# Second block: a chunk's own products ahead of portions, functions and loads moved, the final norm joined to the down products

**Trace summary.** One profiled execution on the slowest core, in us unless ns is written; L12 is line 12 of the kernel. 1 busy time (PEld: TensorE's weight loads), 2 busy tenths in 40 slices (PEclk: granted clock), 3 DMA queues, 4 the chain that ended last, 5 costly groups with the idle time before them and its releaser, 6 DMA issues. The chain is left out here.

```text
span 3425.0 us, 39059 instructions
## 1 busy us (share of the span) xinstructions
PE 3193.0 (93%) x15380; PEld 2467.0 (72%) x15380; DVE 1891.8 (55%) x2871; ACT 1214.3 (35%) x1871; POOL 672.1 (20%) x640
## 2 busy tenths in 40 slices
PE   7999999999999999999998888988787999999996
PEld 4476577777887788888886776664475878888775
DVE  5536756663153744444668253454755385655557
ACT  2324743332222533333324322631301253333444
POOL 3101000001100345440010001010000035554442
PEclk7999999999999999999999999997898999999998
DMA  5431021113242322227672133044233132323864
GB/s 229 185 123 50 3 79 40 39 41 130 99 151 99 117 83 83 84 71 286 242 270 78 53 98 111 14 141 124 83 106 140 54 115 99 117 99 105 294 209 163
DMA packets 129501, 402.91 MB, mean 118 GB/s; under 512 B 16263, under 2 KB 33671, under 8 KB 115112
## 3 DMA queue, kind: packets, MB, share of 16 engines
q1 hardware_dynamic: 88024, 267.32, 22.5%
q0 software_dynamic: 24640, 124.68, 9.6%
q10 hardware_dynamic: 16656, 8.42, 1.2%
HBM read 318.98 MB, written 81.40 MB: 117 GB/s over the span
## 5 line engine op out<-in xcount | busy, mean ns | idle before, releaser
L2423 POOL TENSOR_TENSOR quad_raw<-quad_raw 128x512 f32<-128x512 f32 x160 | 233.5, 1460 | 130.1 <-DMA quad_raw<-in_w_gu 123.8
L2555 PE MATMUL banks<-block_t_high,quad_low 128*128 128x512 f32 x608 | 236.6, 389 | 0.0
L2708 ACT ACTIVATE quad_partial<-banks 128x512 f32<-128x512 f32 x160 | 95.7, 598 | 248.0 <-PE banks L2555 237.5
L2555 PE MATMUL banks<-block_b_high,quad_low 128*128 128x512 f32 x456 | 177.5, 389 | 0.0
L2554 PE MATMUL banks<-block_t_low,quad_high_b 128*128 128x512 f32 x456 | 177.4, 389 | 0.0
L2553 PE MATMUL banks<-block_t_high,quad_high_b 128*128 128x512 f32 x456 | 177.4, 389 | 0.0
L2056 DVE SCALAR_TENSOR_TENSOR x<-x,work,banks 128x128 f32<-128x128 f32 x320 | 111.3, 348 | 97.2 <-PE banks L1823 75.2
L3569 PE MATMUL banks<-mix_high,ring_parts 128*128 128x512 f32 x320 | 134.8, 421 | 13.9 <-ACT work L3628 6.1
L2794 DVE TENSOR_TENSOR quad_gated<-banks,quad_partial 128x512 f32<-128x512 f32 x40 | 27.7, 692 | 216.9 <-PE banks L2555 210.2
L2899 PE MATMUL banks<-hidden_high,pair_high 128*128 128x512 f32 x352 | 138.0, 392 | 1.9 <-DVE x L2958 1.9
L2901 PE MATMUL banks<-hidden_high,pair_low 128*128 128x512 f32 x352 | 137.7, 391 | 0.0
(11 more groups left out here) (663 smaller groups left out, 8449.6 us busy)
## 6 DMA issues: line engine op xcount, KB each, us to landing
quad_raw<-in_w_gu SPq DMA_DIRECT2D x40, 768.0 KB, 4.2
condition_space<-in_mod_w POOLq DMA_DIRECT2D x24, 1024.0 KB, 5.7
pair_raw<-in_w_down SPq DMA_DIRECT2D x22, 1024.0 KB, 4.9
down_raw<-in_w_down SPq DMA_DIRECT2D x33, 512.0 KB, 4.5
columns_raw<-ffn_blocks SPq DMA_DIRECT2D x33, 512.0 KB, 6.0
weight_ring<-in_w_merge SPq DMA_DIRECT2D x24, 512.0 KB, 3.7
quad_raw<-in_w_gu SPq DMA_DIRECT2D x48, 256.0 KB, 3.2
weight_ring<-in_dft SPq DMA_DIRECT2D x12, 1024.0 KB, 5.0
```

The lines of the kernel that those rows point to most:

```text
L2423: e.tensor_tensor(self.weight(n, out), self.weight(n, a), self.weight(n, b), op).then_inc(self.sums.sem, 1)
L2555: mm = e.matmul(bank, w_lo[:, k], hi[:, k], start=False, stop=(k == 3), skip_group_check=again)
```

**Starting point.**

| what | value |
| --- | --- |
| median of 3 runs | 3423.81 us (3414.42 to 3424.53) |
| the profiled execution's own time | 3427.02 us |
| its span | 3425.0 us |
| mean granted TensorE clock | 0.963 |
| PE busy | 3193.0 us, 93% |
| DVE busy | 1891.8 us, 55% |
| ACT busy | 1214.3 us, 35% |
| POOL busy | 672.1 us, 20% |
| PE busy from 1900 to 2400 us of the span | 430.5 of 500 us |
| the four stores of the result | 1024 KB each, 4.3 us from issue to landing (median) |

**Computes.**

```python
def second_block(x, ...):
    for l in range(DEPTH):
        sh1, sc1, g1, sh2, sc2, g2 = ...
        h = rms_norm(x) * (1 + sc1) + sh1
        u = h @ w_in[l]
        y_ssd = ssd_mixer(u[..., :OFF_NA], ...)        # Mamba: scan in chunks of 128 tokens
        y_na = rms_norm(neighborhood_attention(u[..., OFF_NA:OFF_ML], ...), ...)
        y_ml = mlstm_mixer(u[..., OFF_ML:OFF_HY], ...)
        y_hy = hyena_mixer(u[..., OFF_HY:], ...)       # two-sided convolutions with filters made by a small network
        y = jnp.concatenate([y_ssd, y_na, y_ml, y_hy], axis=-1) @ w_out[l]
        x = x + g1 * y
        h = rms_norm(x) * (1 + sc2) + sh2
        x = x + g2 * ((jax.nn.silu(h @ ffn_w_gate[l]) * (h @ ffn_w_up[l])) @ ffn_w_down[l])
    return rms_norm(x, final_norm_g)

def ssd_chunk_scan(x, dt, A, Bm, Cm):
    ...
    decay = jnp.exp(jnp.where(lower, a_cum[..., :, None] - a_cum[..., None, :], -jnp.inf))
    scores = jnp.einsum('bcthn,bcshn->bhcts', Cm, Bm) * decay
    y_diag = jnp.einsum('bhcts,bcshp->bcthp', scores, xdt)      # a chunk's own products
    ...                                                         # states carried from chunk to chunk
    y_off = jnp.einsum('bcthn,bchpn,bhct->bcthp', Cm, prev, jnp.exp(a_cum))
    return (y_diag + y_off).reshape(b, L, H, P)
```

**Modification.**

- Mamba outputs: the products of a chunk's own scores come right behind the next chunk's scores, ahead of the ten portions (chunk 0: behind eight of them).
- Mamba columns: the logarithm comes first of ScalarE's four functions and has a wait of its own. `to_fm` with a gain takes its sums of squares after 2 portions of the 12.
- Attention: 29 portions ahead in place of 20.
- mLSTM: the sigmoid of the output gate moves from the rows to the end of the states, and GpSimd's multiplication with the gains waits for it; four of the first chunk's eight portions come ahead of its scores; the rows' first 9 portions become 12 and the next 5 become 2.
- Hyena filters: the first half of the sum is loaded by the sync queue ahead of the Fourier tables, the second half by GpSimd's queue as the whole was; the first product waits for the first half.
- Final norm: it is joined to the down products. Two tiles are scaled before the last banks; the last four squares have tiles of their own and go to TensorE one by one in place of being added; the logarithm's table is asked for ahead of them; the result is stored in nine pieces of two or one tile.

```diff
@@ -1055,22 +1055,59 @@
              vector=in_turn(lb_terms, weave(filt["vector"], vector), lb_bounds, filt["stored"]))
-def norm_last(pg, name, src, dst, gain, squares, sync):
-    of_half = Roots(pg, squares, pg.scratch(2, HALF))
-    scaled = pg.shared_sem("norm_scaled", 2 * KT)
-    bank = pg.ps[:, 1, :]
-    def vector(e):
-        for s in range(2):
-            of_half.rt.wait(e, s + 1)
-            for k in range(KT):
-                e.scalar_tensor_tensor(out=dst(s)[:, k, :], in0=src(s)[:, k, :], scalar=gain(k), in1=of_half.rs[:, s, :],
-                                       op0=ALU.mult, op1=ALU.mult).then_inc(scaled.sem, 1)
-    pg.stage(name=name, sync=lambda e: sync(e, scaled), tensor=lambda e: of_half.sum(e, 1, bank),
-             scalar=lambda e: of_half.root(e, 1, bank), vector=vector)
+class LastNorm:
+    AHEAD = 2
+    PIECES = [(0, 0, 2), (0, 2, 2), (0, 4, 2), (0, 6, 2), (1, 0, 2), (1, 2, 2), (1, 4, 2), (1, 6, 1), (1, 7, 1)]
+    def __init__(self, pg, gain):
+        self.pg, self.gain = pg, gain
+        self.of_half = Roots(pg, pg.squares, pg.scratch(2, HALF))
+        self.out = [Mem(pg.big, M_H + at * T, M_END)(KT, HALF) for at in (2, 6)]
+        self.late = Mem(pg.big, M_F + 4096 + 9 * HALF, M_END)(4, HALF)
+        self.bank = pg.ps[:, 6, :]
+        self.scaled = pg.shared_sem("norm_scaled", 2 * KT)
+    def scale(self, e, s, tiles):
+        self.of_half.rt.wait(e, s + 1)
+        for k in tiles:
+            e.scalar_tensor_tensor(out=self.out[s][:, k, :], in0=self.pg.x[:, k, s * HALF:(s + 1) * HALF], scalar=self.gain(k),
+                                   in1=self.of_half.rs[:, s, :], op0=ALU.mult, op1=ALU.mult).then_inc(self.scaled.sem, 1)
+    def late_squares(self, e, f0):
+        pg, squares = self.pg, self.pg.squares
+        e.activation(pg.silu_c[:, 0, 0:1], pg.eps, ACT.Ln, bias=pg.eps[:, 0:1], scale=1.0)
+        for j in range(4):
+            tile, s = squares.order[12 + j]
+            e.wait_ge(pg.ps_free, f0 + 12 + j + 1)
+            e.activation(self.late[:, j, :], pg.x[:, tile, s * HALF:(s + 1) * HALF], ACT.Square).then_inc(squares.squared.sem, 1)
+        self.of_half.root(e, 1, self.bank)
+    def late_sum(self, e):
+        pg, squares = self.pg, self.pg.squares
+        squares.added.wait(e, squares.adds_below(11) + 1)
+        e.matmul(self.bank, pg.ones, squares.sums[:, 1, :], start=True, stop=False)
+        for j in range(4):
+            squares.squared.wait(e, 12 + j + 1)
+            mm = e.matmul(self.bank, pg.ones, self.late[:, j, :], start=False, stop=(j == 3))
+        mm.then_inc(self.of_half.ms.sem, 1)
+    def stage(self, name, stored):
+        pg = self.pg
+        def sync(e):
+            for s, k, n in self.PIECES:
+                self.scaled.wait(e, KT * s + k + n)
+                e.dma_start(pg.out[:, k:k + n, s * HALF:(s + 1) * HALF], self.out[s][:, k:k + n, :]).then_inc(stored, 16)
+        pg.stage(name=name, sync=sync)
+        return 16 * len(self.PIECES)
 def setup(pg):
@@ -3154,6 +3191,7 @@
                 mm.then_inc(used.sem, 1)
+        pg.last_norm.late_sum(e)
@@ -3197,9 +3235,10 @@
             if n == 38:
-                take_squares(e, 8, 12)
+                take_squares(e, 8, 10)
         squares.roots.root(e, 0, pg.ps[:, 7, :])
-        take_squares(e, 12, 16)
+        take_squares(e, 10, 12)
+        pg.last_norm.late_squares(e, f0)
@@ -3265,17 +3304,18 @@
             if n == 38:
-                for i in range(8, 12):
+                for i in range(8, 10):
                     squares.add(e, i)
+        pg.last_norm.scale(e, 0, range(LastNorm.AHEAD))
+        for i in range(10, 12):
+            squares.add(e, i)
         added.wait(e, 2)
...
             onto(tile, s, pg.ps[:, i - 12, :]).then_inc(pg.ps_free, 1)
-            if i >= 14:
-                squares.add(e, i - 2)
-        squares.add(e, 14)
-        squares.add(e, 15)
+        pg.last_norm.scale(e, 0, range(LastNorm.AHEAD, KT))
+        pg.last_norm.scale(e, 1, range(KT))
@@ -3390,6 +3430,7 @@
 SSD_PACE = 10
+NA_AHEAD = 29
 ML_PACE = 8
@@ -3702,18 +3743,21 @@
         ch = pg.vchain(e)
-        yield ahead
+        yield min(ahead, 2)
         if gain:
...
             e.drain().then_inc(sums.sem, 1)
+            yield ahead - min(ahead, 2)
             roots.wait(e, 1)
...
                                        op0=ALU.mult, op1=ALU.mult).then_inc(ready.sem, 1)
+        else:
+            yield ahead - min(ahead, 2)
         yield NCH * each
@@ -3753,7 +3797,7 @@
         "turned", "turned_copied", "cols_turned", "cols_copied"))
-    l_rd, l_cp = (pg.shared_sem(n, 1).sem for n in ("chunk_carries", "exponents_ready"))
+    l_rd, l_cp = (pg.shared_sem(n, c).sem for n, c in (("chunk_carries", 1), ("exponents_ready", 2)))
     e_rd = pg.sem("ssd_exps")
@@ -3780,8 +3824,9 @@
         e.wait_ge(l_cp, 1)
+        e.activation(nac, nac, ACT.Ln)
+        e.wait_ge(l_cp, 2)
         e.activation(ea, acT, ACT.Exp)
-        e.activation(nac, nac, ACT.Ln)
         e.activation(cd, last, ACT.Exp)
@@ -3792,10 +3837,10 @@
             yield 1
+        c_cols.wait(e, NCH)
+        e.tensor_scalar(nac, dtT, LEAST, None, ALU.max).then_inc(l_cp, 1)
         e.wait_ge(l_rd, 1)
-        c_cols.wait(e, NCH)
         ch(e.tensor_copy(last, pg.ps[:, 4, 0:64].rearrange("p (r c) -> p r c", c=NCH)))
-        ch(e.tensor_scalar(nac, dtT, LEAST, None, ALU.max))
         e.tensor_tensor(wc, last.rearrange("p r c -> p c r"), acT, ALU.subtract).then_inc(l_cp, 1)
@@ -3875,16 +3920,23 @@
-        pre(0)
-        for c in range(NCH):
-            if c + 1 < NCH:
-                pre(c + 1)
-            yield SSD_PACE
+        def own(c):
             s2_rd.wait(e, c + 1)
...
             mm.then_inc(y_rd.sem, 1)
+        pre(0)
+        pre(1)
+        yield SSD_PACE - 2
+        own(0)
+        yield 2
+        for c in range(1, NCH):
+            if c + 1 < NCH:
+                pre(c + 1)
+            own(c)
+            yield SSD_PACE
@@ -3982,7 +4034,7 @@
     def tensor(e):
-        yield 20
+        yield NA_AHEAD
         moved.wait(e, 16 * 6)
@@ -4170,12 +4222,12 @@
         ch(e.memset(V1[:, :, :, 64:65], 1.0))
-        yield 9
+        yield 12
         gates.wait(e, 64)
...
         sp.vector_abs(e)
-        yield 5
+        yield 2
         sp.vector_plus(e)
@@ -4222,8 +4274,6 @@
             e.activation(v, v, ACT.Exp)
-        loaded.wait(e, 16 * 11)
-        e.activation(OG, OG, ACT.Sigmoid)
         e.wait_ge(rows_stored, 32)
@@ -4315,6 +4365,8 @@
             yield 1
+        loaded.wait(e, 16 * 11)
+        e.activation(OG, OG, ACT.Sigmoid)
@@ -4332,11 +4384,12 @@
         pre(0)
+        yield 4
         for c in range(NCH):
...
                 pre(c + 1)
-            yield ML_PACE
+            yield ML_PACE if c else ML_PACE - 4
             if c:
@@ -4390,6 +4443,8 @@
                 masked(c + 1)
+            if c == 0:
+                yield 4
             x2_rd.wait(e, c + 1)
@@ -4433,7 +4488,7 @@
     def gate_gains(e):
-        e.wait_ge(pg.stage_done, 3 * (k_at + 1))
+        e.wait_ge(pg.stage_done, 3 * (k_at + 3))
         e.tensor_tensor(OG, OG, pg.param("ml_g").unsqueeze(1).to_broadcast([P, NCH, 256]), ALU.mult).then_inc(gains, 1)
@@ -4476,6 +4531,7 @@
         self.proj.full.wait(e, len(self.proj.pieces))
+        e.dma_start(self.SUM[:, 0:4, :], pg.filter_sum[:, 0:4, :]).then_inc(self.loaded[0], 16)
         for n in range(4):
@@ -4485,7 +4541,7 @@
         self.proj.full.wait(e, len(self.proj.pieces))
-        e.dma_start(self.SUM, pg.filter_sum).then_inc(self.sums_loaded.sem, 16)
+        e.dma_start(self.SUM[:, 4:8, :], pg.filter_sum[:, 4:8, :]).then_inc(self.sums_loaded.sem, 16)
         e.dma_start(self.DIFF, pg.filter_diff).then_inc(self.diffs_loaded.sem, 16)
@@ -4499,15 +4555,16 @@
             yield
-        self.sums_loaded.wait(e, 16)
         rhs = lambda t, k: (self.SUM, self.DIFF)[t][:, k, :]
...
             t, odd = divmod(q, 2)
+            if v == 1:
+                self.sums_loaded.wait(e, 16)
             if v == 2:
...
             if q == 0:
-                e.wait_ge(self.loaded[n % 2], 16 * (n // 2 + 1))
+                e.wait_ge(self.loaded[n % 2], 16 * (n // 2 + (1 if n % 2 else 2)))
             if v >= 2:
@@ -4832,15 +4887,9 @@
         lambda k: pg.sc2b[:, k:k + 1], lambda k: pg.mod2[:, 24 + k:25 + k])
+    pg.last_norm = LastNorm(pg, lambda k: pg.col("final_g", k))
     pg.stored = pg.sem("output_stored")
-    def store(e, scaled):
-        for n in range(4):
-            s, k = divmod(4 * n, KT)
-            scaled.wait(e, 4 * (n + 1))
-            at = slice(s * HALF, (s + 1) * HALF)
-            e.dma_start(pg.out[:, k:k + 4, at], h[:, k:k + 4, at]).then_inc(pg.stored, 16)
-    norm_last(pg, "norm_final", half(x), half(h), lambda k: pg.col("final_g", k), pg.squares, store)
+    pg.stored_all = pg.last_norm.stage("norm_final", pg.stored)
@@ -4929,7 +4978,7 @@
             e.wait_ge(pg.stage_done, 3 * stages[-1]["until"])
```

(5 more changed lines are left out.)

**Forecast.** TensorE's standstills were taken to bound the second block, VectorE and the store the end. Mixers 18 us plus end 6 made 24, less a quarter for returning waits: 18 us, so 3406 us, range 3393 to 3418.

**Outcome.** The edit saved 1.2% of the run time.

| what | before | after |
| --- | --- | --- |
| median | 3421.18 us, 4 runs (3414.42 to 3424.53) | 3378.88 us, 4 runs (3369.53 to 3391.22) |
| ratio, 95% interval | | 0.9876 (0.9849 to 0.9903) |
| the profiled execution, its span | 3427.02 us, 3425.0 us | 3369.53 us, 3367.7 us |
| mean granted TensorE clock | 0.963 | 0.972 |
| PE busy | 3193.0 us | 3175.1 us |

The account below looks back on a forecast made before the run.

Parts of the forecast that it names:

- 6 us for that order: Mamba chunks: the 12.7 us wait for the finished sum mostly goes, but own products may wait for masked scores; counted 6.
- the case against the forecast: Own products wait about 3 us in each of eight chunks; attention's norm idles TensorE 10 us, low clock behind; 3427 us.
- The deduction of a quarter: Whole kernel: some waits return elsewhere, a quarter by estimate, so the 24 us sum becomes 18.
- Logarithm first in the Mamba columns: Mamba columns: logarithm before the exponentials takes one table load and the logarithm off the 7.0 us wait: 3 us.
- Earlier sums for the Mamba norm: Mamba norm: its root starts earlier, saving 4 of 5.8 us.
- Nine more portions ahead of the attention: Attention: they cover the 6.0 us wait for values but leave its norm, where TensorE ended 4.2 us early: nothing net.
- Filter in two parts and the mLSTM's early portions: Filter wait of 8.3 us shortens by 3, only half the sum being needed first; mLSTM's four early portions give 2.
- The joined final norm: Kernel's end: second group of scalings begins near 3409.6, 4.6 us earlier; smaller last store gives 1.5 more; together 6.

**Why the prediction had the direction and missed the size.**

Forecast were 3406 us and 18 us less; measured were 3379 and 42 less, below the range. **The main cause of the gain is the Mamba chunk's order**: with a chunk's own products moved ahead of its ten portions and nothing else, the kernel before became 17.5 us faster (ratio 0.9949, 0.9932 to 0.9965), and with that alone put back in the changed kernel the ratio to before went from 0.9876 to 0.9941, about 22 us. That is two fifths to a half of the whole.

**The term that failed: 6 us for that order.** The prediction read a wait of 12.7 us, six times 2.1, of the next scores for VectorE's finished sum and said it "should mostly go", then halved it, since own products without portions ahead "may wait for the masked scores". Two things were wrong in it.
- The new wait didn't come. VectorE masks a chunk's scores one turn before the own products that use them: in the changed kernel the masked scores were ready 3.4 to 9.0 us ahead of TensorE in all eight chunks. The one wait of 1.8 us that is left is of the old kind, for chunk 0's finished sum, whose own products have only two portions between them and the next scores.
- The clock was left out of the sum; only the case against the forecast had it, for another stop. Behind four of the six stops TensorE ran at 1.2 GHz for 3.4 us each, 13.6 us of the 109.2 us of chunks. With the order alone changed none of it was left while products ran, the same 414 instructions were busy 83.3 us in place of 90.5, and the stretch was 18.9 us shorter: 11.6 us of stops and 7.3 us of busy time, 6.8 of which the clock explains. A rough price of this kernel's short stops is therefore 1.6 us for each microsecond of wait.

The cause is the distance, not the order. With own products left behind six portions and the other four put between them and the next chunk's scores, the kernel took 3405.6 us and the stretch 89.9 us, the same as with own products first.

**The deduction of a quarter** ("some waits return elsewhere") was wrong too. It took 6 us from the 24. The rows show waits that grew in the attention, which had been counted: 4.2 to 6.3 us behind it, and one of 2.2 us for its norm. Elsewhere none came back, and no stretch grew by more than 1.2 us.

**Point by point for the rest**, by stretches (from the start of one TensorE instruction to that of another) of the traces with and without each part:
- Logarithm first in the Mamba columns, forecast 3 us: 3.2 us in every kernel that has it (42.1 to 42.2 against 45.3 to 45.4). ScalarE loads two tables in place of three, and the logarithm is done ahead of the last carries.
- Earlier sums for the Mamba norm, forecast 4 us: TensorE's wait fell from 5.8 to 1.0 us, and the stretch of the chunks, 90.2 us with own products first alone, was 86.3 with the whole change. Right.
- Nine more portions ahead of the attention, forecast nothing: with the changed kernel's 29 put back to 20 the stretch over the attention grew by 1.1 us and the one behind it by 1.9, each in one execution. So it was not nothing but 1 to 3 us; the wait for the values (5.3 us) is exchanged for waits around the attention's norm, since there are only 64 portions.
- Filter in two parts and the mLSTM's early portions, forecast 5 us: 7 us (stretch 139.4 to 141.7 without, 132.1 to 134.4 with). The first filter product's wait fell from 8.3 to 4.4 us, now for the Fourier tables and not for the sum. In the same stretch TensorE stood at 1.2 GHz for 43 us before and 21 after, again a term that was left out. The two parts were not told apart.
- The sigmoid's move wasn't in the sum. The stretch that it stands in took 80.3 to 82.0 us without and 74.8 to 77.4 with, about 5 us less. About 3 of them are the sigmoid's by the traces: it and its table stood 3.1 us ahead of ScalarE's copy for which TensorE waited. No kernel with this move alone was run. The moved portions of the mLSTM rows, the other candidate, are not the reason: with them alone put back the stretch stayed at 74.8.
- The joined final norm, forecast 6 us: the end behind the last down product's start was 4.3 us shorter with the whole change (16.2 against 20.5) and 2.8 us with the norm alone (17.7). The execution ended 3.4 us behind the last scaling in place of 5.4, and 4.9 us with the norm alone: 2.0 or 0.5, where 1.5 was forecast for the smaller last store. The second group of scalings began 7.4 us behind the last down product's start in place of 9.8, so 2.4 us earlier and not 4.6: the products of the four late squares ended 2.5 us behind the last square, as ScalarE's row below shows, where the prediction had the root ready by 3409.6 us. By time alone this part can't be told from nothing (ratio 0.9994, 0.998 to 1.0008).

ScalarE at the end of the kernel after:

```profile
3351.16 2.60 ACT L1089 ACTIVATE work<-x 128x512 f32<-128x512 f32 x4 [0.89 <-DVE x L3265]
3356.23 0.69 ACT L594 ACTIVATE work<-banks,parameters 128x512 f32<-128x512 f32 x1 [2.47 <-PE banks L1099]
3356.94 1.28 ACT L595 ACT_TABLE_LOAD   x1
3358.23 0.63 ACT L595 ACTIVATE work<-work 128x512 f32<-128x512 f32 x1
```

The Trainium skill, "ScalarE: Activation LUTs", section "Table sets: the hidden batching unit", says that a logarithm followed by an exponential needs one table load, as one set has both. This trace differs: the row shows a load of 1.28 us between the two, and the measurement decides.

The parts add up to about 3 + 19 + 4 + 1 + 5 + 7 + 4 = 43 us by their stretches (columns, chunks' order, Mamba norm, attention, sigmoid's stretch, filters, end), beside 42 by the medians. What the two profiled executions differ by beyond that (57 us) is mostly in stages that the change doesn't touch: 5.9 us ahead of the Mamba columns and 4.8 in the down products.

**What to carry to other kernels.**

Where a fill is woven into a chain that goes back and forth between engines, put the fill right behind the products whose result another engine must finish before the next ones, and count portions until they cover that engine's operations; here it made no difference on which side of the other portions the products stood. Price a short stop of a busy TensorE with the low clock behind it, which here added about six tenths to the wait. A function with a table of its own that nobody needs yet should not stand ahead of the copy that frees a bank.

**What the runs showed of the hardware.**

Stops of 2.1 us were followed by stretches at 1.2 GHz of 3.4 us each, though only behind some of them: behind four of six before (13.6 us) and three of six in the changed kernel with the old order (10.2 us). TensorE had run again for 0.3 to 1.4 us when the clock fell. In the changed kernel the chunks had none.

A table load took 1.28 us, and the next function began 0.02 us behind it (2304.98 + 1.28 to 2306.28). The Trainium skill, "ScalarE: Activation LUTs", section "What ACT_TABLE_LOAD costs", puts a switch at about 1283 ns for the load and 1380 ns for a drain; the first agrees, the second isn't seen in these rows.

The same down products took 225.1 to 230.6 us in eight profiled executions, whether or not the kernel's code for them was changed.
